# A hybrid decoder layer on eight cores: another order of first loads, norm products, log sigmoid and convolution

### What is the reference?

```python
xn = rmsnorm(x, ln_mix);  z = xn @ w_in          # q, k, v, forget logits, GLU value, GLU gate
logf = log_sigmoid(f_logit + b_f)                # cumulated along the sequence: a bias of the logits
logits = q @ k.T * scale + F[t] - F[s]           # causal
y_attn = softmax(logits) @ v
u = a * sigmoid(g)
y_conv = silu(layernorm(depthwise_conv31(u) + b))
h = x + concat(rmsnorm(y_attn), rmsnorm(y_conv)) @ w_out
h = h + peer(rmsnorm(h))                         # top 16 of 128 x 128 experts, 8 heads
out = h + sigmoid(rmsnorm(h) @ w_gate) * (p @ w_proj)
```

### Which lines change?

Three of the four loads of x move from ScalarE's queue to SyncE's, each ahead of a key tile. The two halves of the summed squares are added on VectorE, and one product for each token tile takes the place of two. ScalarE makes the log sigmoid behind the first two splits of values; TensorE's transposes for it stand behind those of the queries. The first pass over the values uses the high part before it waits for the low one. GpSimd begins its products once the third value tile is split, and all eight sums stand behind the attention bias on VectorE.

```diff
             for i in range(1, CC):
+                sp.dma_start(xr[:, 2 * i:2 * i + 2], xT[:, 2 * i:2 * i + 2]).then_inc(x_in[i], 16)
                 load(K0 + i)
...
                 pool.wait_ge(u_done, c // 2 + 1)
+                if n == 0:
+                    pool.wait_ge(wlo_done, split_count(4 * CC - 2))
...
-            for i in range(1, KC // 2):
-                act.dma_start(xr[:, 2 * i:2 * i + 2], xT[:, 2 * i:2 * i + 2]).then_inc(x_in[i], 16)
...
             glu_out(0)
-            (Abs, Exp, Ln of fz)
             act.wait_ge(qgain_done, 2)
...
             glu_out(1)
+            (Abs, Exp, Ln of fz)
             split_hi(3 * CC + 2)
...
+            dve.wait_ge(xsq_used, CC - 1)
+            dve.tensor_tensor(xacc[:, 0], xacc[:, 0], xacc[:, 1], ALU.add).then_inc(xsq_used, 1)
...
-            conv_sums(0, 1)
+            gated(1)
+            split_lo(3 * CC)
+            split_lo(3 * CC + 1)
             dve.wait_ge(f_raw, 5)
             dve.wait_ge(f_act, 3)
...
-            gated(1)
-            split_lo(3 * CC)
-            split_lo(3 * CC + 1)
-            conv_sums(1, 2)
             split_lo(3 * CC + 2)
...
             dve.tensor_tensor(bias[96:P], negf[96:P], bias[96:P], ALU.subtract).then_inc(neg_lo, 1)
-            conv_sums(2, 2 * CC)
+            conv_sums(0, 2 * CC)
...
+            def value_rows(tiles, i, ahead=False):
+                tok = [slice(t * P, (t + 1) * P) for t in tiles]
+                if ahead:
+                    pe.wait_ge(whi_done, split_count(3 * CC + i))
                 for k in (2 * i, 2 * i + 1):
                     w = slice(k % 2 * DA, (k % 2 + 1) * DA)
+                    for n, t in enumerate(tiles):
+                        pe.matmul(ps[:, VBANK[t]], xhi[:, k, tok[n]], whi[:, i, w], start=(k == 0), stop=False)
+                        pe.matmul(ps[:, VBANK[t]], xlo[:, k, tok[n]], whi[:, i, w], start=False, stop=False)
+                if ahead:
+                    pe.wait_ge(wlo_done, split_count(3 * CC + i))
+                (the products with wlo, as before)
...
-            pe.wait_ge(xsq_used, CC - 1)
+            pe.wait_ge(xsq_used, CC)
             for t in range(TT):
-                (two products of xacc[:, i], i in 0 and 1)
+                last = sum_over_features(xacc[:, 0, t * P:(t + 1) * P], ps[:, SUMS, 4 + 2 * t:6 + 2 * t], ones_d[:, 0:2])
...
             for i in range(CC):
-                pe.wait_ge(wlo_done, split_count(3 * CC + i))
-                value_rows((0, 1), i)
-                if i == 0:
+                value_rows((0, 1), i, ahead=True)
+                if i == 1:
                     pe.wait_ge(nls_done, 1)
```

More of the change, by code:

```diff
@@ L564, in _ @@
             glu_out(0)
[L565 to L570, removed]
             act.wait_ge(qgain_done, 2)
@@ L578, in _ @@
             glu_out(1)
+            act.wait_ge(f_raw, 4)
+            act.activation(fz[:, 1], fz[:, 0], ACT.Abs).then_inc(f_act, 1)
+            act.wait_ge(f_act, 1)
+            act.activation(fz[:, 2], fz[:, 1], ACT.Exp, scale=-1.0).then_inc(f_act, 1)
+            act.wait_ge(f_act, 2)
+            act.activation(fz[:, 1], fz[:, 2], ACT.Ln, bias=1.0).then_inc(f_act, 1)
             split_hi(3 * CC + 2)
@@ L1014, in _ @@
         def _(pe):
[L1015 to L1020, removed]
             def key_tile(i):
@@ L1039, in key_tile @@
                 return last
-            def value_rows(tiles, i):
+            def value_rows(tiles, i, ahead=False):
+                tok = [slice(t * P, (t + 1) * P) for t in tiles]
+                if ahead:
+                    pe.wait_ge(whi_done, split_count(3 * CC + i))
                 for k in (2 * i, 2 * i + 1):
                     w = slice(k % 2 * DA, (k % 2 + 1) * DA)
-                    for t in tiles:
-                        last = split_products(ps[:, VBANK[t]], k, t, w, k == 0, k == KC - 1)
+                    for n, t in enumerate(tiles):
[3 more added lines that the diff above has]
+                    pe.wait_ge(wlo_done, split_count(3 * CC + i))
+                for k in (2 * i, 2 * i + 1):
+                    w = slice(k % 2 * DA, (k % 2 + 1) * DA)
+                    for n, t in enumerate(tiles):
+                        last = pe.matmul(ps[:, VBANK[t]], xhi[:, k, tok[n]], wlo[:, i, w], start=False, stop=(k == KC - 1))
                         if k == KC - 1:
@@ L1117, in _ @@
                 last.then_inc(kT_mm, 1)
[L1118 to L1122, removed]
             rows_to_features(0)
@@ L1129, in _ @@
             last.then_inc(qT_mm, 1)
+            pe.wait_ge(fT_done, 1)
+            for t in range(TT):
+                at = t * 2 * H
+                last = pe.transpose(ps[:, FBANK, at:at + 2 * H], fT[:, t * P:(t + 1) * P], ident[0:2 * H, 0:2 * H])
+            last.then_inc(fT_mm, 1)
             pe.wait_ge(qs_done, 1)
```

### What did one profiled run look like?

How to read it: one execution, slowest core, us unless ns; L and a number is a source line. 1 busy time by engine, 2 the same in 40 slices (tenths; PEclk the granted TensorE clock), 3 DMA queues, 4 the chain that set the end, 5 groups by cost and what they waited for, 6 DMA issues and landing times.

```text
span 356.9 us, 3058 instructions; the slowest of 8 cores (345.7 to 356.9 us)
## 1 busy us (share of the span) xinstructions
PE 206.2 (58%) x1056; PEld 112.3 (31%) x1056; DVE 193.3 (54%) x407; ACT 81.3 (23%) x130; POOL 170.2 (48%) x163
## 2 busy tenths in 40 slices
PE   0899999799998786008820056620000045777885
PEld 0688767586865455002200011100000001111133
DVE  1499366897712688999137894065688750000011
ACT  2575549704741303101100011000000000000032
POOL 7000003756100288877788876556578855351000
PEclk9988799898899999556975559985555558699999
DMA  6999999353899499999999999999999999997100
GB/s 187 339 307 340 336 327 316 121 164 119 241 288 322 151 250 315 323 348 325 341 332 315 324 330 329 332 343 325 326 343 324 326 322 341 319 336 248 52 6 29
DMA packets 28286, 98.69 MB, mean 277 GB/s; under 512 B 3184, under 2 KB 4080, under 8 KB 28272
## 3 DMA queue, kind: packets, MB, share of 16 engines
q0 software_dynamic: 19520, 71.31, 61.5%
q1 hardware_dynamic: 8032, 25.10, 21.5%
q10 hardware_dynamic: 720, 2.10, 2.0%
HBM read 98.23 MB, written 0.26 MB: 276 GB/s over the span
## 4 chain that ended last, share of the span: by engine, by line
DMA 43%; PE 29%; DVE 9%; POOL 8%; issue 5%; ACT 4%; SPq 0%; DVEq 0%; POOLq 0%; ACTq 0%
DMA raw<-v_in,idx 24%; DMA raw<-u_in,idx 17%; POOL raw L465 8%; DVE junk L968 5%; PE ps L1029 3%; PE ps L1018 3%; PE ps L1035 2%; PE ps L1032 2%; PE ps L1019 2%; PE ps L1020 2%; DMA raw<-stream_in 2%; PE ps L1332 2%; PE ps L1205 2%; PE ps L1314 2%; PE ps L1086 2%
## 5 line engine op out<-in xcount | busy, mean ns | idle before, releaser
L1314 PE MATMUL ps<-raw,dg 128*64 128x512 f32 x256 | 75.0, 689 | 127.3 <-DMA raw<-v_in,idx 77.9
L968 DVE SCALAR_TENSOR_TENSOR junk<-raw,xn 128x1024 f32<-128x1024 f32 x64 | 78.4, 1225 | 50.8 <-DMA raw<-u_in,idx 47.1
L465 POOL DMA_INDIRECT raw<-u_in,idx x64 | 69.4, 1084 | 51.5 <-DVE idx L932 21.9
L465 POOL DMA_INDIRECT raw<-v_in,idx x64 | 71.8, 1122 | 30.7 <-PE ps L1314 15.1
L1314 PEld LDWEIGHTS ps<-raw,dg 128*64 128x64 f32 x256 | 15.9, 150 | 185.6 <-issue 89.2
L450 POOL TENSOR_TENSOR products<-u,colc 128x992 f32<-128x992 f32 x6 | 14.8, 2475 | 52.6 <-ACT u L549 50.2
L994 DVE TENSOR_TENSOR h<-ps,h 128x512 f32<-128x512 f32 x1 | 0.7, 692 | 50.3 <-PE ps L1314 50.3
L660 ACT ACTIVATE gel<-dot 128x16 f32<-128x16 f32 x4 | 0.9, 215 | 116.4 <-DVE junk L968 116.4
L695 DVE TENSOR_TENSOR wlo<-raw,whi 128x1024 fp32r<-128x1024 f32 x15 | 20.1, 1362 | 5.7 <-ACT whi L500 5.7
L500 ACT ACTIVATE whi<-raw 128x1024 fp32r<-128x1024 f32 x15 | 15.2, 1050 | 11.4 <-PE ps L1035 5.2
L1029 PE MATMUL ps<-whi,xhi 128*128 128x512 f32 x32 | 10.6, 461 | 10.1 <-ACT whi L505 10.1
(11 more groups left out here) (241 smaller groups left out, 342.5 us busy)
## 6 DMA issues: line engine op xcount, KB each, us to landing
raw<-stream_in SPq DMA_DIRECT2D x35, 512.0 KB, 15.3
late<-stream_in SPq DMA_DIRECT2D x8, 512.0 KB, 14.9
gate_w<-gate_in POOLq DMA_DIRECT2D x4, 1024.0 KB, 18.7
xr<-xT_in ACTq DMA_DIRECT2D x3, 512.0 KB, 13.2
ppw<-stream_in SPq DMA_DIRECT2D x2, 512.0 KB, 4.1
raw<-u_in,idx POOLq DMA_INDIRECT x64, 21.8
raw<-v_in,idx POOLq DMA_INDIRECT x64, 21.8
xr<-xT_in ACTq DMA_DIRECT2D x2, 256.0 KB, 6.4
```

Of the source, the lines that this page charges most:

```text
L465: pool.indirect_dma_start(raw[:, row_slot(m)], None, expert_u if rows == "u" else expert_v, bass.IndirectOffsetOnAxis(ap=idx[:, j, i:i + 1 ...
L968: dve.scalar_tensor_tensor(junk[:], raw[:, row_slot(m)], 1.0, xn2[:], ALU.mult, ALU.mult, accum_out=dot[:, j, i:i + 1]).then_inc(dot_done, 1)
L1314: last = pe.matmul(ps[own_half(i), PEER], dg[:, j % 2, n], raw[:, row_slot(m), i * S:(i + 1) * S], start=((j, n) == (0, 0)), stop=((j, n) ...
```

### What were the times without the change?

| what | value |
|---|---|
| time, median of 3 runs | 359.24 us (359.12 to 364.23) |
| time of the profiled execution, and its span | 358.9 us, 356.9 us on core 5 |
| spans of the eight cores | 345.7 to 356.9 us |
| busy: PE, DVE, POOL, ACT | 206.2, 193.3, 170.2, 81.3 us |
| chain that ended last: DMA, PE, DVE, POOL | 43%, 29%, 9%, 8% |
| norm products of all tokens on PE (L1070), 16 passes | 2.20 us, from 37.44 us |
| PE busy in 67 to 84 us and 84 to 100 us | 17.00 and 16.00 us |
| DMA share in 67 to 84 and in 100 to 121 us | 0.39 and 0.85 |

### What happened to the run time?

Run time went up by 2.2%.

| | before | after |
|---|---|---|
| time, median, this comparison | 361.74 us (359.12 to 371.59) | 367.26 us (366.37 to 376.47) |
| ratio, with its 95% interval | | 1.0217 [1.0161, 1.0272] |
| ratio in a second comparison | | 1.0322 [1.0149, 1.0495] |
| profiled execution, and its span | 358.9 us, 356.9 us on core 5 | 366.37 us, 364.2 us on core 1 |

The change made the kernel slower, by more than forecast: 367.26 us lies above the range that ended at 366.0. The whole interval lies above 1; whether the loss is more or less than 2% it leaves open. The experiments ran on one chip, called chip 1 here; it is not recorded whether the first two traces come from it. Cores 4 to 7 of chip 1 were slowed in many executions, so for the experiments the spans of cores 0 to 3 stand beside the times.

What follows compares the result with a forecast made beforehand. Until 121 us TensorE was taken to bound the kernel, with the gathers behind it. All gain eaten, 359.2 + 3.5 = 362.7 us, 8 times in 10 between 359.5 and 366.0.

Steps and rivals of the forecast that it cites:

- the mechanism: TensorE in the values: it reaches the channel sum early and stands still some 7 us, because the convolution ends later.
- the early gains: Before the values: one norm product for two saves about 1 us; values begin near 63.8 us instead of 66.90.
- all gain would be eaten: TensorE at the channel sum: its wait of some 7 us uses up the earlier start, giving 362.7 us.
- resumes 3 us later: TensorE behind the channel sum: the sum comes at 90.5 us instead of 87.24, so TensorE resumes 3 us later.
- the slow restart: TensorE just behind its wait for the channel sum: probably a little slower at first, by 0.5 us.
- the way to no loss: GpSimd begins at 67 us and the sums keep up: channel sum at about 86.5 us, time 358.5 us.

### Why the forecast had the right direction and the wrong size

**The main cause.** The move of the convolution (GpSimd begins once the third value tile is split, and all eight sums over taps stand behind the attention bias on VectorE) made the kernel slower, and it alone does it. With that part alone put into the old kernel, cores 0 to 3 took 353.1 us where the old kernel takes 345.4 and the whole change 354.0. With the whole change but the convolution put back they took 346.6 us. The product that reuses a buffer must wait for the sum that frees it. The old order had two sums ahead of the bias, so five products were made when the bias was ready and three were left; the new order has none ahead of it, so five are left. On core 5 of the two kernels traced on one chip, the bias is ready at 73.44 us instead of 70.97, and the first product behind it starts at 74.80 instead of 72.33: that is 2.5 us. Five products end 10.5 us later, at 85.34, where three took 6.4 us, to 78.73: that is 4.1 us. Together they are the 6.6 us by which TensorE takes the channel sum later (88.3 instead of 81.6 us, means of the cores). TensorE stands before it for 6.6 to 8.2 us where it stood 0.7, and the gathers begin 8.4 us later. From there to the end cores 0 to 3 take 231.7 us, and 232.1 before.

**Right: the mechanism, and the early gains.** The forecast said that TensorE would reach the values 3.1 us earlier and stand some 7 us at the channel sum. It reached them 2.8 us earlier (58.5 for 61.2 us, on one chip) and stood up to 8.2 us. The norm products fell from 1.95 to 1.05 us on that chip, a gain of 0.9 us where about 1 was forecast. That all gain would be eaten held even more strongly than said: without the convolution's move the other parts bring TensorE to the attention bias 3.5 us earlier and then make it wait 3.7 us for an unchanged channel sum.

**The step that failed: the term "resumes 3 us later".** It was sized at 3.3 us for the channel sum (90.5 against 87.24 us) and 0.5 us for the slow restart; on one chip it measures 6.6 and 1.8 us, together 8.4. Two things were missed in it.

1. VectorE's instructions that make the attention bias were priced as before. The forecast had the fourth product start near 77 us. In its trace the old kernel's bias was ready at 77.19 us (VectorE, core 5):

```profile
76.50 0.69 DVE L804 TENSOR_TENSOR bias<-xacc,bias 32x512 fp32r<-32x512 f32 x1
```

So it put that product level with the old bias; on one chip it starts at 74.80 us, 3.8 us behind the old bias at 70.97. The rest of the term was sized a little too large: from the fourth product to the end of the channel sum the forecast has 13.5 us, its own prices (five products at 2.12, then 1.19, 0.42 and 0.61) add up to 12.8, and 12.8 was measured. What the forecast left out is a collision: GpSimd's first three products now run exactly while VectorE makes the scan, the last split and the subtraction. These took 2.08, 1.23 and 0.69 us on core 5 and now take 2.42, 3.04 and 2.54 us. The starts of the two engines' instructions interleave as if one waited for the other: the split ends at 70.87, about 1.1 us after GpSimd's second product ended at 69.79; the third product ends 2.0 us after that split; and the subtraction ends 0.55 us after the third product at 72.89. The three products together take 2.0 us more than later ones with nothing of this kind beside them (5.28 and 3.15 us for 4.30 and 2.13). The GPSIMD Engine Reference of the Trainium skill, in Specifications, says that GpSimd's ways into the on-chip memory are shared with VectorE and that VectorE instructions with two tensor inputs from there contend. The traces agree: the split and the subtraction stretch, while the sums over taps, with one input, keep 1.19 us beside running products. TensorE then waits 1.56 us for the split and 1.43 us for the bias, takes the bias 0.9 us earlier instead of 4 us, and the fourth product waits 1.9 us for its buffer.

2. The restart. Behind the wait of 8.16 us TensorE's products run at 0.43 us each, the pace of its 1.2 GHz level, until about 91 us (granted clock 0.50 in 87.7 to 91 us), and at 0.23 us, the pace of 2.4 GHz, after it. From the channel sum to the transposes it took 10.9 us where it took 9.2. The forecast had 0.5 us for this. The Trainium skill, TensorE: Matmul & The Clock Gate, in HAM oscillation — how this bites in real kernels, says that such a pause makes the next products start at half clock. The trace agrees with its 0.50.

**Why the first two traces seemed to agree.** They show 3.5 us between the first gathers, the very number of the forecast, while the times differed by about 7. That agreement was chance: in 10 to 37 us, where TensorE makes the keys, the trace of the old kernel had 0.86 to 0.88 of the clock and that of the new one 0.95 to 1.00. The old kernel traced again, with 0.96 to 1.00 there, took its channel sum at 81.6 us instead of 85.6 and began its gathers at 113.6 instead of 118.3. A comparison on one chip gave 8.4 us in the front and 8.6 us in the spans. This is not the miss itself, for the forecast took both of its sides from the slower trace.

**What was wrong with the way to no loss.** It asked for GpSimd to start at 67 us, for sums that keep up and for a channel sum at about 86.5 us. On core 5, whose rows the forecast used, GpSimd did start at 65.0 us in the first trace of the new kernel, and TensorE still took the sum only at 88.16. An earlier start alone can't bring the sums forward: the first of them stands behind the bias, and only three buffers can be filled before it.

**How the lateness acts.** With TensorE's take of the channel sum moved two weight tiles later, the gathers began 2.9 us earlier than in the changed kernel (119.2 for 122.1 us on six cores). The rest of the loss stayed, for the layer norm hangs on the same sum and TensorE then waited 2.37 us for that. How the 6.6 us divide between GpSimd's later start and the place of the sums was not tried with a kernel of its own, for one kernel holds both. The rows of core 5 allow an estimate of what the collision costs: at 2.13 us each the first three products would end at 70.9 us, and at the old 4.0 us the bias and its first sum would be done by then, so the fourth product could start 3.9 us earlier than 74.80.

### What carries over to other kernels?

When a chain on a helper engine (here eight products of 2.1 us and their sums) ends within a microsecond of the engine that consumes it, find the instruction that holds it, here the attention bias ahead of the sums, and count what is left behind that: five products instead of three cost 4.1 us. Moving work to avoid a collision moves the collision: look at what the other engine runs in the new place and whether those instructions have two inputs in the on-chip memory. And before two traces are subtracted, compare the granted clock in a stretch that the change doesn't touch.

### What did the runs show of the hardware that was not expected?

- The granted clock of the same TensorE work differs between executions of one kernel: 0.86 to 0.88 on the eight cores in 10 to 37 us in one trace of the kernel before and 0.96 to 1.00 in another, and the keys ended 2.3 us apart. What set it was not tried.
- The rows of core 5 look as if GpSimd's and VectorE's two-input instructions alternate rather than slow each other evenly: a split of 1.23 us shows 3.04 us and ends 1.1 us after GpSimd's product, a subtraction of 0.69 us shows 2.54 us and ends 0.55 us after the next, and a product of 2.13 us shows 3.15 us and ends 2.0 us after the split. With the convolution alone moved it is the same: the split shows 3.04 us and ends 1.1 us after the third product.
- In the gather stage ScalarE's copies of the query products (L635, L633 before) stand idle for 9 to 30 us with "remote" as their releaser on the cores of one die only: cores 0 to 3 in the first trace of each kernel (29.5 us on core 1 after, 15.4 us on core 3 before), cores 4 to 7 on chip 1. There core 5 of the kernel before takes 241.3 us from its first gather to the end where cores 0 to 3 take 232.1. Both kernels show it; what lies behind it was not tried.
